# Another order of the dilations of the first four heads, with the norm and phase steps moved to other iterations

## The edit

The first half takes the dilations in the order 1, 16, 4 instead of 1, 4, 16; the second half keeps 4, 16, 1. The 16 phase steps and the four pairs of sines lie in the first two iterations instead of the first three. Of the eight norm steps of the first half, six lie in the third iteration and two in the fourth, instead of eight in the fourth; each waits for the accumulation of its own chunk instead of for all 48 blocks.

```diff
-GROUP = (0, 1, 2, 1, 2, 0)
-DIL = (1, 4, 16, 4, 16, 1)
+GROUP = (0, 2, 1, 1, 2, 0)
+DIL = (1, 16, 4, 4, 16, 1)
...
-    PHASE_STEPS = {(0, 3): (0, 0), (0, 5): (0, 1), (0, 7): (0, 2), (0, 9): (0, 3),
-                   (1, 3): (1, 0), (1, 5): (1, 1), (1, 7): (1, 2), (1, 9): (1, 3),
-                   (2, 0): (2, 0), (2, 1): (2, 1), (2, 3): (2, 2), (2, 4): (2, 3),
-                   (2, 7): (3, 0), (2, 9): (3, 1), (2, 11): (3, 2), (2, 12): (3, 3)}
-    PHASE_SINES = {(0, 11): 0, (1, 11): 1, (2, 6): 2, (2, 14): 3}
+    PHASE_STEPS = {(q // 2, 2 + 6 * (q % 2) + step): (q, step) for q in range(4) for step in range(4)}
+    PHASE_SINES = {(q // 2, 7 + 6 * (q % 2)): q for q in range(4)}
...
-    NORM_LN = {(3, 0): (0,), (3, 1): (1,), (3, 3): (2,), (3, 5): (3,), (3, 7): (4,), (3, 9): (5,), (3, 11): (6,),
-               (3, 13): (7,), (5, 5): (0,), (5, 7): (1,), (5, 9): (2,), (5, 11): (3,), (5, 13): (4,), (5, 15): (5,)}
-    NORM_MUL = {(3, 1): (0, 1), (3, 3): (2,), (3, 5): (3,), (3, 7): (4,), (3, 9): (5,), (3, 11): (6,), (3, 13): (7,),
-                (5, 5): (0,), (5, 7): (1,), (5, 9): (2,), (5, 11): (3,), (5, 13): (4,), (5, 15): (5,)}
+    NORM_LN = {(2, 5): (0,), (2, 7): (1,), (2, 9): (2,), (2, 11): (3,), (2, 13): (4,), (2, 15): (5,), (3, 1): (6,),
+               (3, 3): (7,), (5, 5): (0,), (5, 7): (1,), (5, 9): (2,), (5, 11): (3,), (5, 13): (4,), (5, 15): (5,)}
+    NORM_MUL = NORM_LN
...
-        e.wait_ge(v_acc, 84 + 4 * tc if hq else 48)
+        e.wait_ge(v_acc, (84 if hq else 36) + 4 * tc)
```

## The computation

```python
DILATION_GROUPS = ((128, 1), (512, 4), (2048, 16))   # (window, dilation), 8 heads of 64 each
q = apply_rope(q, pos); k = apply_rope(k, pos)
for g, (window, dilation) in enumerate(DILATION_GROUPS):
    # query t reads keys t - j*dilation, j = 0..window/dilation
    o_g, lse_g = dilated_group_attention(q[:, :, g], k[:, :, g], v[:, :, g], window, dilation)
    outs.append(o_g); lses.append(lse_g)
wts = softmax(stack(lses), axis=0)
attn = sum(wts[..., None] * stack(outs), axis=0)
```

## The kernel as it stood

| what | value |
|---|---|
| time, median of 3 runs | 1306.71 us (1305.84 to 1308.72) |
| the profiled execution: its time, its span | 1308.09 us, 1306.5 us |
| PE (TensorE matmul) busy | 1175.4 us, 90% |
| DVE (VectorE) busy | 705.5 us, 54% |
| ACT (ScalarE) busy | 400.3 us, 31% |
| POOL (GpSimd) busy | 323.7 us, 25% |
| chain of work that ended last | PE 77%, DVE 9%, issue 6%, DMA 4%, ACT 3% |

### Profiler output for the unedited kernel

How to read it: one execution, slowest core, us unless ns; L and a number is a source line. 1 busy time by engine, 2 the same in 40 slices (tenths; PEclk the granted TensorE clock), 3 DMA queues, 4 the chain that set the end, 5 groups by cost and what they waited for, 6 DMA issues and landing times.

```text
span 1306.5 us, 20672 instructions; the slowest of 8 cores (1293.4 to 1306.5 us)
## 1 busy us (share of the span) xinstructions
PE 1175.4 (90%) x7428; PEld 613.6 (47%) x7528; DVE 705.5 (54%) x979; ACT 400.3 (31%) x527; POOL 323.7 (25%) x337
## 2 busy tenths in 40 slices
PE   4789989799788966779999998999999999999997
PEld 3564464546355544444444443444444444444443
DVE  5788748588594839852244543554441252144225
ACT  4471242433444135542215252424011111101110
POOL 4203645344353423212123534303000000000000
PEclk9899889999898975589999999999999999999999
DMA  9926979986853993299334416848154227315102
GB/s 155 190 114 146 118 119 155 126 113 99 145 66 70 107 222 137 104 233 271 135 113 158 177 68 225 282 135 309 65 182 172 70 91 258 130 65 200 58 13 84
DMA packets 45667, 185.59 MB, mean 142 GB/s; under 512 B 5536, under 2 KB 16544, under 8 KB 35104
## 3 DMA queue, kind: packets, MB, share of 16 engines
q1 hardware_dynamic: 33024, 126.03, 29.0%
q0 software_dynamic: 12544, 58.23, 28.3%
HBM read 193.73 MB, written 58.70 MB: 193 GB/s over the span
## 4 chain that ended last, share of the span: by engine, by line
PE 77%; DVE 9%; issue 6%; DMA 4%; ACT 3%; POOL 1%; DVEq 0%; ACTq 0%; POOLq 0%; SPq 0%
PE ps L1098 23%; PE ps L1118 12%; PE ps L806 10%; PE ps L1023 8%; PE ps L852 6%; PE ps L1065 4%; PE ps L820 2%; PE ps L907 2%; DVE BM L415 2%; PE ps L1033 2%; PE ps L1038 2%; PE ps L838 2%; DMA xin<-x 1%; PE ps L1008 1%; DMA WB<-w_qkv 1%
## 5 line engine op out<-in xcount | busy, mean ns | idle before, releaser
L1098 PE MATMUL ps<-xT,WF 128*128 128x512 bf16 x1379 | 302.9, 379 | 1.5
L1098 PEld LDWEIGHTS ps<-xT,WF 128*128 128x128 bf16 x1408 | 137.6, 98 | 165.7
L806 PE MATMUL ps<-xT,WB 128*128 128x512 bf16 x738 | 182.3, 391 | 16.9 <-DVE RC L346 7.3
L732 DVE TENSOR_TENSOR AT<-ps,SG 128x512 bf16<-128x512 f32 x88 | 60.9, 692 | 209.1 <-PE ps L1098 204.2
L1118 PE MATMUL ps<-Wdn,AT 128*128 128x512 bf16 x689 | 151.6, 379 | 2.8 <-DVE xT L650 2.0
L1417 POOL TENSOR_SCALAR_AFFINE_SELECT PB<-PB 128x512 bf16<-128x512 bf16 x150 | 109.7, 751 | 137.2 <-ACT PB L1158 137.2
L1158 ACT ACTIVATE PB<-ps 128x1024 bf16<-128x1024 f32 (+1 forms) x96 | 80.1, 834 | 158.9 <-PE ps L820 157.8
L1317 ACT ACTIVATE SG<-ps 128x512 f32<-128x512 f32 x88 | 52.5, 597 | 225.6 <-PE ps L1098 222.1
L806 PEld LDWEIGHTS ps<-xT,WB 128*128 128x128 bf16 x768 | 72.3, 100 | 99.0 <-issue 30.9
L1023 PE MATMUL ps<-xT,WG 128*128 128x512 bf16 x505 | 114.9, 379 | 0.4
L1118 PEld LDWEIGHTS ps<-Wdn,AT 128*128 128x128 bf16 x704 | 68.9, 98 | 84.7 <-issue 2.0
(11 more groups left out here) (162 smaller groups left out, 1386.0 us busy)
## 6 DMA issues: line engine op xcount, KB each, us to landing
WF<-ffb SPq DMA_DIRECT2D x44, 1024.0 KB, 9.1
WG<-gtb SPq DMA_DIRECT2D x24, 512.0 KB, 3.7
ffb<-w_ff POOLq DMA_DIRECT2D x11, 1024.0 KB, 39.9
XJ<-x POOLq DMA_DIRECT2D x16, 512.0 KB, 3.9
hscr<-HT POOLq DMA_DIRECT2D x16, 512.0 KB, 5.7
XJ<-hscr SPq DMA_DIRECT2D x16, 512.0 KB, 4.8
WB<-w_qkv POOLq DMA_DIRECT2D x5, 1536.0 KB, 13.1
out<-PRE SPq DMA_DIRECT2D x15, 512.0 KB, 2.6
```

The costliest lines, as they stand in the source:

```text
L732: e.tensor_tensor(out=AT[:, f, :], in0=PS[1 + 2 * (f % 2)], in1=SG[:], op=ALU.mult).then_inc(v_at, 1)
L806: ins = e.matmul(PS[bank], lhsT=WB[it % 2][:, kt, off:off + 128], rhs=xT[:, kt, tc * 512:(tc + 1) * 512], start=(kt == 0), stop=(kt == NKT ...
L1098: ins = e.matmul(PS[2 * (f % 2) + which], lhsT=WF[kk % NWS][:, kt, which, (f % 2) * 128:(f % 2) * 128 + 128], rhs=xT[:, kt, qt * 512:(qt + ...
```

## Timing with the edit

Change in run time: -0.72%.

The changed kernel takes 1299.13 us (median of 6 runs), the kernel before 1307.05 us (median of 6 too). The ratio is 0.9928, 95% interval [0.9903, 0.9954]; of 1307.05 us that is 9.4 us less, between 6.0 and 12.7.

What follows compares the result with a forecast made beforehand. TensorE was taken to bound the kernel, paced through PSUM by VectorE's rotary products and ScalarE's exponentials. The terms, -9.5 + 2 + 3 - 3, gave about -7.5 us, hence 1299 us, range 1292 to 1304.

Steps and rivals of the forecast that it cites:

- Norm steps pile up at the fourth's start, which costs 9.5 us: Fourth iteration's first four blocks: normalisation waits for the third's last accumulation; starting it chunk by chunk earlier removes about 9.5 us.
- The norm steps themselves cost the same in the third, plus 2 us for adding instead of copying: Third iteration: six norm steps keep their cost after the move; 2 us allowed for adding where the old stretch copied.
- The old second iteration's phase group leaves, which returns 1 to 3: Old second iteration, dilation 4: its one phase group goes elsewhere, returning 1 to 3 us; 3 in the sum.
- The dilation-16 iteration moves unchanged, 64.1 us: Dilation-16 iteration with two phase groups: moves from third to second place and still takes 64.1 us.
- The first iteration's extra group costs 3: First iteration: takes one more phase group, about 3 us, from about 6.4 us for two.
- Rival: the third phase group waits for the store of the first one's table: Third phase group: reused buffer's store, issued at 197 us, lands 20 us late, stopping VectorE; near 1314 us; slower: chance 0.06.

## Afterwards

### Why the prediction was right, and where its sum was mis-sized

The time came out at the forecast (1299 predicted, 1299.13 measured), but several terms of its sum were off, the largest by some 10 us, and in both directions.

**Main cause.** The largest single part of the gain comes from the norm steps, which left the fourth iteration. In the kernel before, the first four heads' eight norm steps lay in the fourth iteration, where they could start only after the last accumulation of the third. With dilation 4 third instead of 16, six fit into the third iteration. The fourth iteration fell from 78.4 to 62.6 us, the first four together from 279.5 to 266.1 (medians of the cores in one execution of each kernel). That the norm steps caused the fall of the fourth is shown: with the changed order and phase steps but the norm steps back in the fourth iteration, it took 77.5 us and the four together 275.4. So moving them is worth 9.3 of the 13.4 us there.

What share of the whole kernel's gain that is stays open. With the norm steps back the ratio to the kernel before was 0.9979 [0.9931, 1.0026], with them moved 0.9928 [0.9903, 0.9954]; with the phase steps alone moved it was 0.9997 [0.9957, 1.0037]. By the mean span of the cores in the session of these experiments, with standard errors under 1 us, the phase steps alone brought 3.5 us (1299.1 to 1295.6), and order and phase steps without the norm steps 6.4 (1292.7). The change itself was not run in that session. A kernel that differs from it only by one pair of sines, one block later, came to 1284.6 us, so 8.1 of those 14.5 us are the norm steps' and that pair's together.

**"Norm steps pile up at the fourth's start, which costs 9.5 us": right on the slowest core.** Its first four blocks went from 21.7 to 11.8 us there, and from 19.1 to 11.7 in the median of the cores, so 7.4. ScalarE works in the order of its program, so a norm step that waits for the last accumulation also holds the next block's exponential, and with it TensorE's scores: these waited 4.8 us for exponentials before, 0.9 us in the change and 5.1 us with the norm steps back.

**"The norm steps themselves cost the same in the third, plus 2 us for adding instead of copying": wrong in size, on the safe side.** The fourth's other twelve blocks, relieved, fell from 59.5 to 49.5 us on the slowest core. The norm steps had cost ten there, seven of them in the last five blocks (27.1 to 19.9 us in the median). In the third the six steps cost 7.1 (67.7 us with them, 60.6 with them put back, in the median). What adding costs was not measured by itself.

**"The old second iteration's phase group leaves, which returns 1 to 3": the step that failed.** I read the price of a phase group off the dilation-16 iterations (64.1 - 57.7 = 6.4 us for two) and carried it to a dilation-4 iteration. There it was larger: a dilation-4 iteration took 69.8 us with one phase group (old second, median of the cores) and 60.6 us with neither phase group nor norm steps (new third with the norm steps put back), 9.2 less. The two lie in different places, so not all of this need be the group; but one group more in the dilation-4 second iteration, with the phase steps alone moved, cost 5.2 us (69.8 to 75.0), also above 3. So the six norm steps took the group's place at no cost: the third iteration needed 70.0 us on the slowest core, against 70.1 for the old second, and 67.7 against 69.8 in the median.

**"The dilation-16 iteration moves unchanged, 64.1 us": wrong by 4.** It took 68.2 us. Its last pair of sines had moved from block 14 to block 13, ahead of block exponentials and value evictions that TensorE waits for; with the sines alone put back to block 14, its last five blocks fell from 24.5 to 20.5 us and the iteration from 68.3 to 64.8 (medians). The third grew by 1.9 us with that, for a reason not found.

**"The first iteration's extra group costs 3": 1.1 on the slowest core** (66.96 to 68.03 us), 0.6 in the median. In the median its blocks 4 to 10 did grow by 2.5 us (27.22 to 29.75), but its first four fell by 0.9 (12.85 to 11.95) and its last five by 1.4 (26.66 to 25.22). The last five have a pair of sines at block 13 instead of 11; that this is why was not tried.

**Rival: the third phase group waits for the store of the first one's table, and the kernel ends near 1314 us.** It did not come: the first two stores went out at 196.4 us, and VectorE began the step that needs the first at 209.23 us without a wait.

On the slowest core the terms add up to -9.9 (pile-up) - 10.0 (rest of the fourth) + 1.1 (first) + 4.1 (dilation 16) - 0.1 (third against old second) = -14.8 us, twice the -7.5 forecast; in the median of the cores the sum is -13.4. The measured time fell by only 9.4 us (6.0 to 12.7). The two profiled executions are 14.6 us apart (1308.09 and 1293.45), because the change's lies 4.0 us under the mean of the executions behind the ratio (1297.5) and that of the kernel before 1.2 above its mean (1306.8). So the traced sum is that of a short execution of the change against a rather long one of the kernel before; why executions of one kernel differ by that much stays open. The hit at 1299 is therefore in part luck: the time goes by the sum of several terms that were off in both directions.

**One mechanism behind two of the misses** (the rest of the fourth, and the dilation-16 iteration). Late in an iteration, TensorE does value projections whose PSUM banks ScalarE must empty, and scores that wait for ScalarE's exponentials. Work put into ScalarE's order there was paid in full. With the three norm steps of the third iteration's last five blocks moved to blocks with rotary products (one to the third's block 10, two into the fourth), those five blocks took 18.7 us instead of 26.6, the steps cost about 1 us each where they went, and the kernel reached 0.9869 [0.9838, 0.9900] of the time before. A norm step among those blocks held ScalarE for 2.2 us (logarithm at 313.87, next block exponential at 316.03) and TensorE stood still for 1.83 us; three such steps are 6.5 us of ScalarE, and the five blocks were longer by 7.9. Whether this also sets the price of a phase group was not tried. The Trainium skill ("ScalarE: Activation LUTs", Table sets: the hidden batching unit) says that one table set holds both the exponential and the logarithm; the trace agrees, no table load lies between the two.

### What to carry to other kernels

Price side work by the place it takes in the order of the engine that others wait for, not by its own duration: the same norm step cost about 1 us where VectorE was busy nearly all the time (29.42 of 31.22 us) and some 2.6 us (7.9 us for three) where TensorE waited for ScalarE. Look for a term's price in a stretch of the same kind as the one it leaves or enters. Work that needs a sum over several passes can start in the last pass if that pass finishes the sum piece by piece.

### What the runs showed of the hardware

The clock followed the stalls. In the first four blocks of the fourth iteration before, where TensorE was busy 16.09 of 21.7 us, its granted clock was 0.76 of full speed (its levels are 1.2 and 2.4 GHz, so a part of the stretch ran at the lower), and the 92 matmuls recorded there kept it busy for those 16.09 us. In the same blocks of the change the clock was 1.00, and 88 took 10.05 of 11.8 us. Among the last five blocks of the change's third iteration TensorE stood still twice for 1.83 us; behind the second wait the clock was 0.69 and 32 value matmuls took 5.21 us. With the norm steps there moved away, the same matmuls took 3.66 us at 1.00. So a part of what a wait cost was paid in slower matmuls after it.
